# The last prompt tile and the sample tokens take their picked expert rows by gather, on VectorE, instead of through the dense expert products

**Trace summary.** How to read it: one execution, slowest core, us unless ns; L and a number is a source line. 1 busy time by engine, 2 the same in 40 slices (tenths; PEclk the granted TensorE clock), 3 DMA queues, 4 the chain that set the end, 5 groups by cost and what they waited for, 6 DMA issues and landing times.

```text
span 4705.6 us, 66771 instructions
## 1 busy us (share of the span) xinstructions
PE 4403.3 (94%) x26658; PEld 2286.1 (49%) x26658; DVE 2359.6 (50%) x4402; ACT 1139.3 (24%) x1664; POOL 1009.2 (21%) x542
## 2 busy tenths in 40 slices
PE   5999686898688999999999999999999999999998
PEld 4675341566335445555555544444444444444443
DVE  4232112776454048989999345555555332332335
ACT  4233110442342023333343311010101111111112
POOL 0000000331020000000000055555655232223222
PEclk9999898998898999999999999999999999999999
DMA  5232625331732157899776686767667444444443
GB/s 190 95 117 69 181 65 195 122 98 48 246 112 103 54 147 231 257 282 293 229 225 207 195 176 143 149 143 148 145 145 157 88 95 92 96 104 92 91 95 102
DMA packets 1028975, 684.62 MB, mean 145 GB/s; under 512 B 847027, under 2 KB 927115, under 8 KB 1020492
## 3 DMA queue, kind: packets, MB, share of 16 engines
q1 hardware_dynamic: 1019236, 596.09, 49.9%
q10 hardware_dynamic: 4896, 71.31, 3.6%
q0 software_dynamic: 4592, 13.64, 0.8%
HBM read 438.53 MB, written 205.97 MB: 137 GB/s over the span
## 4 chain that ended last, share of the span: by engine, by line
PE 62%; DVE 1%; DMA 0%; SPq 0%; issue 0%; ACT 0%; POOL 0%; DVEq 0%; ACTq 0%; POOLq 0%
PE ex_psy L2784 30%; PE ex_psa L2744 29%; PE rt_psg L2767 1%; PE rt_psg L2768 1%; DMA ex_u<-in_peer_u_dram 0%; DVE ex_acc L2691 0%; SPq L2269 0%; DMA ex_gate<-gate_all 0%; DVE rt_hotg L2535 0%; DVE ex_acc L2670 0%; DVE rt_hote L2531 0%; DVE ex_acc L2660 0%; PE ex_psa L2792 0%; PE rt_psp L2755 0%; DVE ex_st L2686 0%
## 5 line engine op out<-in xcount | busy, mean ns | idle before, releaser
L2784 PE MATMUL ex_psy<-ex_vhi,ex_wboth 128*128 128x512 f16 x4352 | 1323.0, 379 | 9.9 <-issue 8.7
L2744 PE MATMUL ex_psa<-h_hi,ex_uth 128*128 128x512 f16 (+1 forms) x3072 | 878.8, 317 | 9.0 <-ACTq L2379 7.3
L2744 PE MATMUL ex_psa<-h_lo,ex_uth 128*128 128x512 f16 (+1 forms) x3072 | 880.3, 317 | 0.0
L2359 POOL TENSOR_SCALAR ex_v<-ex_v 128x1024 f32<-128x1024 f32 x128 | 404.7, 3162 | 2190.9 <-DMA ex_v<-in_peer_v_dram 2190.9
L2784 PE MATMUL ex_psy<-ex_vlo,ex_wboth 128*128 128x512 f16 x2304 | 874.2, 379 | 0.0
L2744 PE MATMUL ex_psa<-h_hi,ex_utl 128*128 128x512 f16 (+1 forms) x3072 | 866.7, 317 | 0.0
L2784 PEld LDWEIGHTS ex_psy<-ex_vhi,ex_wboth 128*128 128x128 f16 x4352 | 426.2, 98 | 520.9 <-issue 11.8
L2653 DVE TENSOR_TENSOR ex_acc<-ex_acc,ex_psy 128x512 f32<-128x512 f32 x540 | 364.3, 684 | 481.6 <-PE ex_psy L2784 481.3
L2392 ACT ACTIVATE ex_wa<-ex_psa 128x512 f32<-128x512 f32 (+1 forms) x384 | 178.4, 472 | 1070.6 <-PE ex_psa L2744 972.3
L2642 DVE SCALAR_TENSOR_TENSOR ex_wa<-ex_wa,ex_gate 128x1088 f32<-128x1088 f32 x128 | 193.9, 1515 | 443.3 <-ACT ex_wa L2392 421.5
L2744 PEld LDWEIGHTS ex_psa<-h_hi,ex_uth 128*128 128x128 f16 x3072 | 292.4, 98 | 250.3 <-ACTq L2379 7.8
(11 more groups left out here) (363 smaller groups left out, 5615.0 us busy)
## 6 DMA issues: line engine op xcount, KB each, us to landing
gate_all<-rt_stage ACTq DMA_DIRECT2D x34, 2048.0 KB, 7.7
ex_gate<-gate_all SPq DMA_DIRECT2D x128, 544.0 KB
ex_u<-in_peer_u_dram SPq DMA_DIRECT2D x128, 512.0 KB, 5.0
ex_v<-in_peer_v_dram SPq DMA_DIRECT2D x128, 512.0 KB, 7.9
act_all<-ex_wa SPq DMA_DIRECT2D x80, 544.0 KB, 3.5
ex_wa<-act_all SPq DMA_DIRECT2D x80, 544.0 KB, 3.8
ad_w<-in_ada_w_dram SPq DMA_DIRECT2D x8, 2048.0 KB, 10.0
sh_w<-in_w_in_dram SPq DMA_DIRECT2D x10, 1024.0 KB, 8.3
```

The lines of the kernel that those rows point to most:

```text
L2359: nc.gpsimd.tensor_scalar(v[s][:, :], v[s][:, :], SPLIT, None, ALU.mult).then_inc(v_sc, 1)
L2744: mm = nc.tensor.matmul(ps_a[:, at:at + e - a], x[s][:, k, :], h[:, k, a:e], start=(k == 0 and j == 0), stop=(k == KD - 1 and j == 2))
L2784: mm = nc.tensor.matmul(ps_y[n % YB][:, :], w, v_[:, a * 512:(a + 1) * 512], start=(j == 0), stop=(j == len(mms) - 1))
```

**Old kernel.**

- time, median of 3 runs: 4712.03 us (4704.97 to 4712.11)
- span of the profiled execution: 4705.6 us
- TensorE busy: 4403.3 us (94%), 26,658 multiplications
- VectorE busy: 2359.6 us (50%)
- ScalarE busy: 1139.3 us (24%)
- GpSimd busy: 1009.2 us (21%)
- moved by DMA: 684.62 MB, 847,027 of 1,028,975 packets under 512 B
- chain that ended last: TensorE 62%, of it L2784 (`unit`) 30% and L2744 (`products`) 29%

**Reference program.**

```python
def peer(h, wq, subkeys, u_tab, v_tab):      # h (N, 1024), u_tab and v_tab (16384, 1024), float32
    qry = (xb @ wq).reshape(blk, 8, 2, 128)
    sc = jnp.einsum('thpd,hpkd->thpk', qry, subkeys)          # 8 heads x 2 halves x 128 keys
    s1, i1 = lax.top_k(sc[:, :, 0], 16); s2, i2 = lax.top_k(sc[:, :, 1], 16)
    cand = (s1[..., :, None] + s2[..., None, :]).reshape(blk, 8, 256)
    sf, ci = lax.top_k(cand, 16)
    eid = e1 * 128 + e2                                       # from i1, i2 and ci
    g = jax.nn.softmax(sf, axis=-1)
    act = jax.nn.gelu(jnp.einsum('td,thkd->thk', xb, u_tab[eid]))
    return jnp.einsum('thk,thkd->td', g * act, v_tab[eid])

y = rms_norm(x + g2 * peer(h2), final_norm_g)                 # h2: the normed and modulated x
```

**Modification.** The dense part keeps 896 tokens (tiles 0 to 6). Tile 7 and the 64 sample tokens are routed first; their expert numbers stay in SBUF as indices. Their 128 picks are taken in 64 batches of three steps: step 0 is pick b of the 128 tokens of tile 7, step 2 is pick 64 + b of them, and step 1 is the sample tokens twice, pick b in partitions 0 to 63 and pick 64 + b in partitions 64 to 127. In each step an indirect DMA of GpSimd gathers 128 rows of u, VectorE multiplies them with the tokens' h and sums along the row, ScalarE takes gelu, VectorE multiplies by the gate, and a second gather brings 128 rows of v, which VectorE multiplies by that weight and adds into `acc`. Group 0 has four batches, groups 1 to 20 one each, the later ones up to four. The h rows come from a new DRAM tensor, `h2_rows`. The banks for the sums of `unit` go from three to four, ScalarE scales v and makes its high part in place of GpSimd, v is loaded a block earlier, and the 80 blocks ahead lie in ten slots of 6, 6, 6, 9, 9, 9, 9, 9, 9 and 8 blocks instead of ten of 8.

```diff
+DT = PT - 1
+DENSE = DT * P
...
-SLOTS, PER_SLOT = PT + 2, 8
-AHEAD = SLOTS * PER_SLOT
+BLOCKS = (6, 6, 6, 9, 9, 9, 9, 9, 9, 8)
+SLOTS, AHEAD = len(BLOCKS), sum(BLOCKS)
...
-GROUPS_A = TOK // BT
+GROUPS_A = DENSE // BT
+ROUTE = (DT, PT) + tuple(range(DT))
+PAIRS = PICKS // 2
+def slot_steps():
+    for n in range(SLOTS):
+        for j in range(BLOCKS[n]):
+            yield n, j, sum(BLOCKS[:n]) + j
+def segments_at(n, i):
+    return [q for q in range(SEGMENTS) if q * 2 * BLOCKS[n] // SEGMENTS == i] if n < len(ROUTE) else []
+def groups_at(half_step):
+    if half_step < 0:
+        return []
+    n, j, _ = list(slot_steps())[half_step // 2]
+    i, steps = 2 * j + half_step % 2, 2 * BLOCKS[n] - 2
+    return [(n - 3) * PER_TILE + q for q in range(PER_TILE) if q * steps // PER_TILE == i] if n >= 3 else []
+def gather_batches(g1, b, kept):
+    at, ahead = isinstance(g1, int), AHEAD // EB
+    if at and g1 == 0:
+        return b, (b - 1 if b else None)
+    if kept:
+        t = g1 + EB - 1
+        return (t if b == 0 else None), (t if b == 2 else t - 1 if at and g1 == 1 and b == 0 else None)
+    t = g1 * EB - 3 * ahead + b
+    if at and g1 == KEYS // EB - 1:
+        return None, (t - 1 if b == 0 else None)
+    return t, (None if at and g1 == ahead + 1 and b == 0 else t - 1)
...
-    UNITS = [(m, a) for m in range(PT + 1) for a in range(2)]
-    SHARE = (range(0, 4), range(4, 8), range(8, 13), range(13, 18))
+    UNITS = [(m, a) for m in range(DT) for a in range(2)]
+    SHARE = (range(0, 3), range(3, 7), range(7, 10), range(10, 14))
-    YB = 3
+    YB = 4
-    SPANS = ((0, 512), (512, SEQ), (SEQ, TOK))
+    SPANS = ((0, 512), (512, DENSE))
...
 # GpSimd
+                steps = ((idx_p, 0), (idx_s, 0), (idx_p, PAIRS))
+                def gather(table, out, landed, batch, freed):
+                    for r, (idx, a) in enumerate(steps):
+                        if batch:
+                            pool.wait_ge(freed, 3 * (batch - 1) + r + 1)
+                        nc.gpsimd.indirect_dma_start(
+                            out=out[r][:, :], out_offset=None, in_=t[table][0],
+                            in_offset=bass.IndirectOffsetOnAxis(ap=idx[:, a + batch:a + batch + 1], axis=0)).then_inc(landed[r], 16)
...
-                        nc.gpsimd.tensor_scalar(v[s][:, :], v[s][:, :], SPLIT, None, ALU.mult).then_inc(v_sc, 1)
...
-                        nc.gpsimd.tensor_copy(v_hi[k][:, :], v[s][:, :]).then_inc(v_hi_done, 1)
                         nc.gpsimd.tensor_tensor(v_lo[k][:, :], v[s][:, :], v_hi[k][:, :], ALU.subtract).then_inc(v_lo_done, 1)
+                        dot, _ = gather_batches(g1, b, kept)
+                        if dot is not None:
+                            gather("peer_v", vg, v_rows, dot, weighted)
+                            if dot + 1 < PAIRS:
+                                gather("peer_u", ug, u_rows, dot + 1, dotted)
...
 # ScalarE
+                        if sums is not None:
+                            at = batch_buffers(b, p, kept)[1]
+                            act.wait_ge(dotted, sums * 3 + 3)
+                            nc.scalar.activation(gelus[:, at, :], dots[:, at, :], ACT.Gelu_apprx_tanh).then_inc(g_gelu, 1)
+                        act.wait_ge(v_in[s], (n - s) * 8 + 16)
+                        nc.scalar.activation(v[s][:, :], v[s][:, :], ACT.Copy, scale=SPLIT).then_inc(v_sc, 1)
+                        act.wait_ge(v_sc, n + 1)
+                        nc.scalar.copy(v_hi[k][:, :], v[s][:, :]).then_inc(v_hi_done, 1)
...
 # VectorE
+                def dot(batch, at, r):
+                    dve.wait_ge(u_rows[r], batch * 16 + 16)
+                    V.scalar_tensor_tensor(ug[r][:, :], ug[r][:, :], 1.0, (x_s if r == 1 else x_p)[:, :], ALU.mult, ALU.mult,
+                                           accum_out=dots[:, at, r:r + 1]).then_inc(dotted, 1)
+                def weighted_sum(batch, at, r):
+                    part = acc[:, PT if r == 1 else DT, :]
+                    dve.wait_ge(v_rows[r], batch * 16 + 16)
...
+                    V.scalar_tensor_tensor(part, vg[r][:, :], weights[:, at, r:r + 1], part, ALU.mult, ALU.add).then_inc(weighted, 1)
...
+                        units = list(SHARE[b]) if g2 is not None and g1 is not None else []
+                        for i in range(max(3, len(units))):
+                            if i < len(units):
+                                add(g2, units[i], 1 - p)
+                            if i == 0 and sum_batch is not None:
+                                weigh(sum_batch, sum_at)
+                            if i < 3 and sum_batch is not None:
+                                weighted_sum(sum_batch, sum_at, i)
+                            if i < 3 and dot_batch is not None:
+                                dot(dot_batch, dot_at, i)
```

More of the change, by code:

```diff
@@ L157, in c @@
         a, n = AT[name]
-        return self.const[0:rows, a:a + n]
+        return self.const[0:rows, a:a + n] if a < KEEP else self.table[0:rows, a - KEEP:a - KEEP + n]
     def sem(self, name):
@@ L1890, in evacuate @@
                 act.wait_ge(turned, n + 1)
-                nc.scalar.copy(h_hi[:, :, n * P:n * P + rows], p_t[n % 2][:, :, 0:rows]).then_inc(hi_done, 1)
+                nc.scalar.copy(columns(h2_hi, n), p_t[n % 2][:, :, 0:rows]).then_inc(hi_done, 1)
             high(0)
@@ L1980, in _, with columns @@
                 nc.gpsimd.tensor_tensor(h[s][r, :], h[s][r, :], shf[kind(n)][r, :], ALU.add).then_inc(h_ready, 1)
+                if n >= DT:
+                    pool.wait_ge(h_ready, n + 1)
+                    pool.dma_start(t["h2_rows"][(n - DT) * P:(n - DT) * P + rows_of(n), :], h[s][r, :]).then_inc(rows_out, 16)
                 pool.wait_ge(stored, n * 16 + 16)
                 pool.sem_inc(o_free, 1)
+            pool.wait_ge(rows_out, 32)
 WSCALE = 16.0
+def columns(h, n):
+    dense, gathered = h
+    return dense[:, :, n * P:(n + 1) * P] if n < DT else gathered[:, :, (n - DT) * P:(n - DT) * P + (P if n < PT else NS)]
 def score_weights(pr, wsc_hi, wsc_lo):
@@ L2101, in _ @@
                 for a in range(0, N, 512):
-                    mms = [(h, w, k) for k in range(KD) for h, w in ((h_hi, wsc_hi), (h_hi, wsc_lo), (h_lo, wsc_hi))]
+                    mms = [(h, w, k) for k in range(KD) for h, w in ((h2_hi, wsc_hi), (h2_hi, wsc_lo), (h2_lo, wsc_hi))]
                     for j, (h, w, k) in enumerate(mms):
-                        mm = nc.tensor.matmul(ps[s][0:rows, a:a + 512], h[:, k, n * P:n * P + rows], w[:, k, a:a + 512],
+                        mm = nc.tensor.matmul(ps[s][0:rows, a:a + 512], columns(h, n)[:, k, :], w[:, k, a:a + 512],
                                               start=(j == 0), stop=(j == len(mms) - 1))
@@ L2186, in experts @@
     turn_clear = pr.sem("ex_turnclear")
+    u_rows, v_rows = ([pr.sem(f"ga_{n}{r}") for r in range(3)] for n in ("u", "v"))
+    x_rows, picked, moved, dotted, g_gelu, g_weight, weighted, cleared = (pr.sem(f"ga_{n}") for n in (
+        "x", "picked", "moved", "dotted", "gelu", "weight", "weighted", "cleared"))
     act_all = t["act_all"]
@@ L2215, in experts @@
         acc = sb("acc", [P, PT + 1, D])
-        gate = [sb(f"gate{s}", [P, TOK]) for s in range(2)]
+        gate = [sb(f"gate{s}", [P, DENSE]) for s in range(2)]
         v = [sb(f"v{s}", [P, D]) for s in range(2)]
@@ L2233, in experts, with run_unrolled @@
             block = late.enter_context(nc.Block("experts"))
+            def run_unrolled(half):
+                half(0, None, 0)
+                for g1 in range(1, NGR):
+                    half(g1, g1 - 1, g1 % 2, g1 <= FIRST)
             def run(eng, half):
@@ L2282, in _ @@
                 load_scores(0)
-                for eb in range(AHEAD):
+                sp.dma_start(x_p[:, :], t["h2_rows"][0:P, :]).then_inc(x_rows, 16)
+                for e in range(2):
+                    sp.dma_start(x_s[e * NS:(e + 1) * NS, :], t["h2_rows"][P:P + NS, :]).then_inc(x_rows, 16)
+                for n, j, eb in slot_steps():
                     load_u(eb + 2, eb % 2)
                     turn(eb + 1, (eb + 1) % 2)
-                    if eb % PER_SLOT == 5 and eb // PER_SLOT < PT:
-                        load_scores(eb // PER_SLOT + 1)
+                    if j == 5 * BLOCKS[n] // 8 and n < PT:
+                        load_scores(n + 1)
+                    if n == 2 and j == 1:
+                        sp.wait_ge(picked, 7)
+                        sp.dma_start(idx_s[NS:P, :], idx_up[:, :]).then_inc(moved, 16)
+                        sp.dma_start(gate_s[NS:P, :], gate_up[:, :]).then_inc(moved, 16)
                     if eb >= 2:
@@ L2371, in _ @@
+                pool.wait_ge(moved, 32)
+                gather("peer_u", ug, u_rows, 0, dotted)
+                run_unrolled(half)
                 for p in range(PT):
@@ L2420, in exponent @@
                     nc.scalar.activation(ex[0:r], ex[0:r], ACT.Exp).then_inc(exp_done, 1)
[L2422 to L2434, removed]
```

(61 more changed lines are left out.)

298 lines of the change are left out of this document (165 added, 133 removed).

**Outcome.** The edit saved 6.6% of the run time.

The kernel takes 4398.89 us after the change (median of 4 runs, 4385.26 to 4408.65), against 4711.02 us before (4 runs in the same comparison): a ratio of 0.934 with a 95% interval of 0.932 to 0.936, 312 us less. The prediction said 4280, with a range of 4190 to 4430.

The account below looks back on a forecast made before the run. The prediction took TensorE as the bound where the change acts, with VectorE limiting the routing stretch. It summed 4712 - 558 + 45 + 20 + 60 = about 4280 us, range 4190 to 4430.

Parts of the forecast that it names:

- TensorE's whole saving: Whole kernel: fewer multiplications and scatter groups would take 558 us off if TensorE stayed the bound everywhere.
- the last term: Reuse and later groups: late gathered rows delay VectorE's additions, and those TensorE's banks; 60 us more lost, an estimate.
- The routing stretch: 80 blocks ahead: VectorE, already busy 551 of 600 us, keeps all nine routings; 890 us instead of 1020.
- The 45 us counted as lost: Routing stretch: 45 us of TensorE's saving stays unused because VectorE has little room.
- 20 us were to be lost: First group: four batches of gathered rows with no sums to hide them; 20 us lost.
- so it fits: VectorE after the change: 384 passes, 470 us; about 29 us in a 36 us reuse group, 54 in a 72 us later group.
- almost all for: Reuse stretch before the change: the DMA engines' 70.1% share was put almost wholly on 196,662 short packets.
- about as tight: Later groups: with 12 MB gathered per group, DMA about as tight as 35 us in a 36 us reuse group.
- The strongest way to the other side: Later groups: gathers occupying GpSimd some 6 us each, 144 us against 89; kernel near 4,900 us; slower given 0.03.

**Why the prediction was right in direction and too hopeful in size.**

**The main cause of the gain held.** TensorE had been busy 599 of 600 us, and the change takes multiplications off it. With the smaller dense part alone, all gathers and their VectorE passes left out, the kernel took 4216.62 us against 4712.11 before: 495 us less. The gathers then gave 182 us back, which leaves the 312 us measured. The prediction had put TensorE's whole saving at 558 us and the losses at 45 + 20 + 60 = 125; the losses came to 558 - 312 = 246. Of the 121 us between the two, 89 are in the last term. (Below, group 0 is the first of the 32 groups of four blocks, the reuse groups are 1 to 20, which load stored activations, and the later groups compute their own.)

**The routing stretch: size nearly right, reason only half.** It was put at 890 us instead of 1020 because VectorE had little room there; it took 891.8 instead of 1016.5. The 45 us counted as lost do not follow from the sum's own figures: TensorE's saving there is 260 x 80 / 128 + 22 = 185 us, and less 130 that leaves 55. Measured it is 185 - 125 = 60. Even without gathers the stretch took 886.9 us, where TensorE's own work is an estimated 830 (80 blocks at a quarter of 72.4 - 36.0 us, which is a later group less a reuse group with TensorE full, and 112 one-hot groups at 0.9 us). With 77 us of VectorE's one-hot passes taken out it took 875.9 us, against the 42 to 52 us of gain that VectorE as the bound would give. ScalarE's waits in that run for the loads of u (82 us) and for the stores of activations (144 us) point to these as the rest, which is not shown; its four times spread over 53 us, so the 16 us are rough as well.

**Group 0: the size came out, the reason is not borne out.** 20 us were to be lost where four batches of gathered rows have no sums beside them. The group took 73.8 us, and 50.7 without gathers: 23 us. But with VectorE's passes on the gathered rows cut to 64 of 1024 columns it still took 74.7 us, and with rows of 256 bytes 65.1. So the length of the passes is not what costs there, and that the number fits is in part luck.

**The step that failed is the last term, 60 us for late DMA.** It was too small, and it had the path wrong. From the first unit of group 1 to the last round of units the gathers cost 149 us (805.7 + 868.5 us with them, 735.8 + 789.3 without).

First, VectorE was set aside with "so it fits", by adding up busy time. The sum was close: 54 us of work in a later group had been estimated, and 347.63 of 500 us are 55 in a group of 79.1. It does fit while nothing is late: with gathered rows of 256 bytes VectorE was busy 401 of 500 us and TensorE full. But VectorE goes through its work in a fixed order, and in the kernel after, from 3500 to 4000 us, it was busy 347.6 us and waited 75.1 us for gates, 48.4 for gathered rows and 27.5 for ScalarE; with 1.3 us behind its own work that is 499.9 of 500, with no wait for TensorE. It had become the engine that sets the pace. Its passes took 574.9 us (272.2 + 214.7 + 88.0) instead of 470, since they and GpSimd's low part of v slow each other. With the passes cut to 64 columns and every gathered byte in place the kernel took 4273.51 us, 125 less, for which the prediction had no term.

Second, the path was another. It was said that late rows delay VectorE's additions and these TensorE's banks. From 2660 to 4150 us TensorE waited 17 us for additions (12.5 + 4.2) and 70 for the low part of v. VectorE waited 159 us for a plain load, the gates, and 66 for gathered rows (54.9 + 11.2). In the later groups a gate load was issued some 24 us after the product that frees its buffer, because the queue first had the load and transposes of u to issue, its last packet came about 10 us later (5 without gathers), and VectorE started 1 us after that (10 without gathers). From the late weights it goes on to ScalarE's high part of v, GpSimd's low part and TensorE's units. (Medians from 3550 to 4150 us, from the issues and the packets of 128 bytes in the two traces.)

The DMA engines' load had been estimated at 35 us in a reuse group, and 0.88 x 39.8 = 35.0 was measured. That was partly luck: the 70.1% share before the change was not "almost all for" short packets, since those of 128 bytes took 37.6 of it and 11,392 larger ones of 4096 and 4352 bytes 32.2. In a later group the engines were to be "about as tight"; with the short passes they were, 0.95 x 72.5 = 69 us, but in the kernel after the same traffic took 1.09 x 79.1 = 86.

**What the give-back is.** No engine is full of work alone. Taking away any one side returned most of the 182 us: rows of 256 bytes instead of 4096, 163 us (4235.56); gate loads cut from 448 KB to 16, 153 us (4245.79); passes of 64 columns, 125 us (4273.51). With the gate load issued first in each block, and all bytes, gathers and passes kept, 72 us came back (4326.86), at a DMA share of 1.10.

- In the later groups (79 us lost) that order alone returned 47, which shows lateness in a fixed order as the larger part. Plain DMA throughput is ruled out there as the bound of the kernel after, as more was moved in the same time both with the gates first (272 GB/s instead of 252) and with short passes (287). The other 32 us stay open; in that run u was the late load.
- In the reuse groups (70 us lost) less traffic of either kind returned nearly everything, 66 us with rows of 256 bytes and 63 with short gates; short passes returned 38 and the other order of loads 12. VectorE still waited for TensorE there, 96 of 700 us. Which load matters is not shown.
- What the long passes do is not split: with them cut VectorE had more slack, but v also landed 4.0 us after issue instead of 12.4 (3.6 without gathers), and GpSimd's low part was faster. ScalarE, the first to need v, waited for it nowhere from 2660 to 4150 us, so v itself was not too late.

Part of the loss is TensorE's clock, for which the prediction had no term. After its pauses the granted clock fell: in 20 us of group 0 in which TensorE was busy only 4.4 us it was 0.50, the lower of its two levels (1.2 GHz), and from 3500 to 4000 us 0.97. A multiplication there took 469.54 / 2275 = 0.206 us of busy time, against 500 / 2485 = 0.201 with TensorE full at 1.00. So of the 42 us lost in these 500, 30 are idle time and 12 are slower work; from 2700 to 3400 us, at 0.97 as well, it is 42 and 23 of 65.

The strongest way to the other side, gathers of 6 us each on GpSimd, was far off: an issue took 0.93 to 2.0 us.

**What to carry to other kernels.**

When work moves from the bounding engine to one that is half idle, don't compare sums of busy time: go through the receiving engine's order and ask for each load how long before its use it is issued, and what of that margin remains when the new traffic doubles its landing time. Loads that were early enough at 0.45 of the DMA engines' share can become the pace at 1.09, even those that the change made smaller. Add up the receiving engine's work and its waits in one stretch: if they fill it and none is for the engine that used to bound, the bound has moved. In a queue of loads, issue what the next engine in order needs first as soon as its buffer is free, and check afterwards which load has taken its place.

**What the runs showed of the hardware.**

- Issue of a gather of 128 rows by GpSimd took 0.94 us on average with VectorE busy for less than a tenth of it, and 1.57 us with VectorE busy for over nine tenths (102 and 209 gathers of the kernel after). With passes of 64 columns the mean for v was 0.98 us, with full passes 1.48. The other way round, a dot of 128x1024 took 1.22 us beside gather issues alone but 2.3 on average (63 dots), and up to 3.15, when GpSimd's low part of v ran during it. That part took 2.13 us with short passes and 2.49 with full ones. The Trainium skill, "SBUF — State Buffer", section "SBUF: two separate sides", says that VectorE and GpSimd lock a shared pair of ports for a whole instruction when VectorE has two inputs in SBUF and GpSimd reads SBUF; these durations agree with such blocking.
- The DMA engines moved 287 GB/s at a share of 0.95 with short passes, and 252 GB/s at 1.09 with full passes in the kernel after. The queue of gathers in it, from 3500 to 4000 us of the two, first after and then with short passes (packets, MB, share of 16 engines):

```profile
q0 software_dynamic: 20937, 76.23, 52.0%
```

```profile
q0 software_dynamic: 24192, 88.09, 44.5%
```

  That is 293 GB/s of engine time (76.23 MB in 0.520 x 500 us) against 396. Same rows, same 4096 bytes each; only the width of VectorE's passes differs. The Trainium skill, "DMA: Bandwidth & Descriptors", section "SWDGE vs HWDGE vs iDMA", says that GpSimd writes the descriptors of its DMAs into SBUF, that VectorE locks it out of that during its two-port modes, and that DMAs issued by hardware are immune to this interference. Here the gathers slowed beside passes with two inputs in SBUF, and loads from SyncE's queue slowed as well (v 4.0 to 12.4 us from issue to landing); by which way is not shown by these runs.
